# Attention of a hybrid block: one head or two heads to a step, with full-row or half-row rotary scores

## What was changed

A step now takes two key tiles of both heads of a pair, so that its scores fill PSUM banks 0 to 3 and its two outputs banks 4 and 5. The rotary query is 64 rows per head; both heads' stand in one 128-row tile `QR`, made once per pair from one projection, and the rotary scores are two half-row matmuls (rows 0 to 63 and 64 to 127), each into its head's bank. The rotation is done by GpSimd in six operations, and GpSimd also finishes all blocks but the last, from a copy `OC` of banks 4 and 5 that ScalarE writes. Keys are made in chunks of 512 in a ring, and the units are spread by a new rule. Denominators of both heads are inverted together. Places 0 and 2, whose stretch does not end at a multiple of 64, take their last key tile of 128 from the input as a "far" tile instead of their own columns. The warm-up matmuls of place 0 are removed. The split of the queries over the cores (`PLAN`) is the same. Of the functions shown above, only the new lines stand in the diff.

```diff
...
-        self.ltiles = [("own", t, min(128, self.e0 - t), 32 + t - s0) for t in range(own0, self.e0, 128)]
+        own1 = self.e0 if self.e0 % 64 == 0 else self.e0 // 128 * 128
+        self.ltiles = [("own", t, min(128, self.e0 - t), 32 + t - s0) for t in range(own0, own1, 128)]
         self.nown = len(self.ltiles)
-        self.ltiles += [("far", t, 128, None) for t in range(0, own0, 128)]
+        self.ltiles += [("far", t, 128, None) for t in list(range(0, own0, 128)) + list(range((own1 + 127) // 128 * 128, self.e0, 128))]
...
+        self.KC = [zsb(az, "KC%d" % i, [2, 512], BF16) for i in range(self.NKC)]
+        self.ACC = zsb(az, "ACC", [2, 512])
+        self.ls = zsb(az, "ls", [2, 512], F32R)
+        self.rl = zsb(az, "rl", [2, 512])
+        self.NOC = 2 if self.s0 == 0 else 1
...
+        def uses(p):
+            us = []
+            for g in range(NG):
+                due = p * SP_ + min(at[g], 2 * g)
+                us += [(due, 0, ("q", p, g, 0)), (due, 1, ("q", p, g, 1)), (due, 2, ("r", p, g))]
+            for c in range((self.eT + 3) // 4):
+                due = p * SP_ + next(i for i, x in enumerate(per) if x[1][-1][0] >= 4 * c)
+                us += [(due, 3, ("k", p, c, 0)), (due, 4, ("k", p, c, 1))]
+                us += [(due + t // 2, 5 + t, ("v", p, 4 * c + t)) for t in (0, 2) if 4 * c + t < self.eT]
+            return sorted(us)
...
-    if C.place == 0:
-        pe_warm(C, pe)
...
+def pe_half(C, pe, o, l, r, at, start):
+    return pe.e.matmul(o, l[at:at + 64], r[at:at + 64], start=start, stop=True, skip_group_check=True, tile_position=(at, 0))
...
+def pe_scores(C, pe, take, x):
+    T, V, A, P = C.T, C.V, C.A, C.P
+    p, g, ti, first, last = C.step(x)
+    a, b = C.GRP[g]
+    for h in range(2):
+        pe.wait_ge(*V.of("q", p, g, h))
+    for i, (j, off, m1) in enumerate(ti):
+        k_ = C.chunk(p, j // 4)
+        k0 = j % 4 * 128
+        for h in range(2):
+            take(2 * i + h, (A, ("exp", x, i)))
+            pe.wait_ge(*A.of("k", p, j // 4, h))
+            pe_mm(pe, C.psum[:, 2 * i + h, off:b - a], k_[:, h, k0:k0 + 128], C.QN[p % 2][:, h, a + off:b], True, False)
+    pe.wait_ge(*P.of("r", p, g))
+    r_ = C.QR[p % 2]
+    for i, (j, off, m1) in enumerate(ti):
+        k_ = C.K2[:, j * 128:j * 128 + 128]
+        pe_half(C, pe, C.psum[:, 2 * i, off:b - a], k_, r_[:, a + off:b], 0, False)
+        pe_half(C, pe, C.psum[:, 2 * i + 1, off:b - a], k_, r_[:, a + off:b], 64, False).then_inc(*T(("qk", x, i)))
...
+def pe_values(C, pe, take, x):
     T, V, A = C.T, C.V, C.A
+    p, g, ti, first, last = C.step(x)
+    w = C.blocks[g]
+    gb = C.gb_of[x]
+    if first:
+        free = (V, ("fin", gb)) if gb == C.NGB - 1 else (A, ("oc", gb))
+        take(4, free)
+        take(5, free)
+    for i, (j, off, m1) in enumerate(ti):
+        pe.wait_ge(*A.of("exp", x, i))
+        if m1 > off:
+            pe.wait_ge(*V.of("ms", x, i))
+        pe.wait_ge(*A.of("v", p, j // 2 * 2))
+        for h in range(2):
+            m = pe_mm(pe, C.psum[:, 4 + h, off:w], C.VH[p % 2][:, j, 128 * h:128 * h + 128], C.PT[2 * (x % 2) + i][:, h, off:w],
+                      first and i == 0, last and i == len(ti) - 1)
+    m.then_inc(*T(("pv", x)))
...
+            pe_scores(C, pe, take, x + 1)
         for u in C.units_at[x]:
             pe_unit(C, pe, take, u)
+        for kg, d, g in C.early_at.get(x, ()):
+            pe_a(C, pe, take, 0, kg, d, g)
+        pe_values(C, pe, take, x)
...
+    if kind == "s":
+        w = C.blocks[p % C.NG]
+        take(b_, (A, ("ln", p, u[2])))
+        pe.wait_ge(*V.of("ls", p))
+        pe_mm(pe, C.psum[:, b_, 0:w], C.onesr[:, :], C.ls[:, u[2], 0:w], True, True).then_inc(*T(u))
+        return
...
+    elif kind == "r":
+        a, b = C.GRP[u[2]]
+        if C.r_before(p, u[2]) is not None:
+            act.wait_ge(*P.of("r", *C.r_before(p, u[2])))
+        act.e.activation(out=C.raw[:, 0:b - a], in_=C.cut(b_, u[2]), func=AF.Copy, scale=1.0).then_inc(*A(u))
...
+        if x >= 2:
+            act.wait_ge(*T.of("pv", x - 2))
+        for i, (j, off, m1) in enumerate(ti):
+            act.wait_ge(*T.of("qk", x, i))
+            if x >= 2 and i < len(C.step(x - 2)[2]):
+                act.wait_ge(*V.of("sum", x - 2, i))
+            act.e.activation(out=C.PT[2 * (x % 2) + i][:, :, off:w], in_=C.psum[:, 2 * i:2 * i + 2, off:w], func=AF.Exp,
+                             scale=ATTN_SCALE).then_inc(*A(("exp", x, i)))
+        if x > 0:
+            for u in C.units_at[x - 1]:
+                act_evict(C, act, u)
+        gb = C.gb_of[x] - 1
+        if first and gb >= 0:
+            w = C.blocks[gb % C.NG]
+            act.wait_ge(*T.of("pv", x - 1))
+            if gb >= C.NOC:
+                act.wait_ge(*P.of("fin", gb - C.NOC))
+            act.e.activation(out=C.OC[gb % C.NOC][:, :, 0:w], in_=C.psum[:, 4:6, 0:w], func=AF.Copy, scale=1.0).then_inc(*A(("oc", gb)))
...
+def dve_sums(C, dve, x):
     T, V, A = C.T, C.V, C.A
+    p, g, ti, first, last = C.step(x)
     w = C.blocks[g]
     gb = C.gb_of[x]
+    for i, (j, off, m1) in enumerate(ti):
+        acc, pt = C.ACC[:, :, off:w], C.PT[2 * (x % 2) + i][:, :, off:w]
+        dve.wait_ge(*A.of("exp", x, i))
+        if m1 > off:
+            dve.wait_ge(*V.of("ms", x, i))
+        if first and i == 0:
+            if gb > 0:
+                dve.wait_ge(*V.of("ls", gb - 1))
+            dve.e.tensor_copy(out=acc, in_=pt).then_inc(*V(("sum", x, i)))
         else:
+            dve.wait_ge(*(V.of("sum", x, i - 1) if i else V.of("sum", x - 1, len(C.step(x - 1)[2]) - 1)))
+            dve_tt(dve, acc, acc, pt, ALU.add).then_inc(*V(("sum", x, i)))
+    if last:
+        dve.wait_ge(*V.of("sum", x, len(ti) - 1))
+        if gb > 0:
+            dve.wait_ge(*T.of("s", gb - 1, 1))
+        dve.e.tensor_copy(out=C.ls[:, :, 0:w], in_=C.ACC[:, :, 0:w]).then_inc(*V(("ls", gb)))
...
+    def after(u):
+        kind, p = u[:2]
+        if kind == "r":
+            a, b = C.GRP[u[2]]
+            w = b - a
+            pool.wait_ge(*A.of(*u))
+            pool.e.tensor_tensor(out=C.qt[:, 0, 0:w], in0=C.raw[:, 0:w], in1=C.CSQ[:, 0, a:b], op=ALU.mult).then_inc(*C.P())
+            for r in range(0, 128, 32):
+                o = r + 32 if r % 64 == 0 else r - 32
+                pool.wait_ge(*C.P.now())
+                pool.e.tensor_tensor(out=C.qt[o:o + 32, 1, 0:w], in0=C.raw[r:r + 32, 0:w], in1=C.CSQ[r:r + 32, 1, a:b], op=ALU.mult).then_inc(*C.P())
+            pool.wait_ge(*C.P.now())
+            if p >= 2:
+                x = C.last_x(p - 2, u[2])
+                pool.wait_ge(*T.of("qk", x, len(C.step(x)[2]) - 1))
+            pool.e.tensor_tensor(out=C.QR[p % 2][:, a:b], in0=C.qt[:, 0, 0:w], in1=C.qt[:, 1, 0:w], op=ALU.add).then_inc(*C.P(u))
...
+    def finish(gb):
+        p, g = divmod(gb, C.NG)
+        a, b = C.GRP[g]
+        gate = C.G[:, 2 * p:2 * p + 2, a:b]
+        pool.wait_ge(*A.of("inv", gb))
+        pool.e.tensor_tensor(out=C.rl[:, :, 0:b - a], in0=C.rl[:, :, 0:b - a], in1=gate, op=ALU.mult).then_inc(*C.P(("rg", gb)))
+        pool.wait_ge(*C.P.of("rg", gb))
+        pool.wait_ge(*A.of("oc", gb))
+        pool.e.tensor_tensor(out=gate, in0=C.OC[gb % C.NOC][:, :, 0:b - a], in1=C.rl[:, :, 0:b - a], op=ALU.mult).then_inc(*C.P(("fin", gb)))
...
-    for h in range(16):
-        cols = np.concatenate([h * 192 + ar(128), h * 192 + 128 + perm])
-        w_uq_t[h] = _tile_w(w_uq[0], cols, 8)
+    w_uq_t = np.empty((8, 128, 3072), np.float32)
+    for p in range(8):
+        h0, h1 = 2 * p * 192, 2 * p * 192 + 192
+        w_uq_t[p, :, :2048] = _tile_w(w_uq[0], np.concatenate([h0 + ar(128), h1 + ar(128)]), 8)
+        w_uq_t[p, :, 2048:] = _tile_w(w_uq[0], np.concatenate([h0 + 128 + ar(64), h1 + 128 + ar(64)]), 8)
...
```

More of the change, by code:

```diff
@@ L300, in place_tiles @@
+        self.rl = zsb(az, "rl", [2, 512])
+        self.NOC = 2 if self.s0 == 0 else 1
+        self.OC = [zsb(az, "OC%d" % i, [2, 512]) for i in range(self.NOC)]
+        self.raw = zsb(az, "raw", [512])
+        self.qt = zsb(az, "qt", [2, 512])
+        self.QN = [zsb(az, "QN%d" % i, [2, n], BF16) for i in range(2)]
+        self.QR = [zsb(az, "QR%d" % i, [n], BF16) for i in range(2)]
         self.PT = [zsb(az, "PT%d" % i, [2, 512], BF16) for i in range(4)]
-        self.ACC = [zsb(az, "ACC%d" % i, [2, 512]) for i in range(2)]
@@ L310, in place_tiles @@
         self.YA = zsb(oz, "YA", [16, nA], BF16)
-        wo_at = [Z_R + 4 * KB * i for i in (1, 2, 3, 0, 4, 5, 6)] + \
-            [Z_P + 32 * n + 4 * KB * i for i in range(2 if nA > 640 else 3)]
+        self.WE = 2 if nA > 640 else 3
+        wo_at = [Z_P + 32 * n + 4 * KB * i for i in range(self.WE)] + [Z_R + 4 * KB * i for i in (0, 4, 5, 6, 1, 2, 3)]
         self.WO = [sb("WO%d" % i, o, [2048], BF16) for i, o in enumerate(wo_at)]
@@ L336, in place_tiles @@
         self.XR = []
-        while len(self.XR) < 8 and max([b - a for a, b in xbz.left()] + [0]) >= 2048:
```

(139 more changed lines are left out.)

344 lines of the change are left out of this document (101 added, 243 removed).

## The computation

```python
# 2 sequences x 4096 tokens, D_MODEL 4096, 16 heads, nope 128, rope 64, value 128, CHUNK 64
xn   = rmsnorm(x, g_in)
proj = xn @ w_in                       # gB, gC, h, z_conv (2048 each), c_q 1024, c_kv 512, k_rope 64, z_attn 2048
y_conv = gB * conv3(gC * h) * silu(z_conv)
q      = rmsnorm(c_q, q_norm_g) @ w_uq        # per head 128 nope + 64 rope
kv     = rmsnorm(c_kv, kv_norm_g) @ w_ukv     # per head 128 nope key + 128 value
q_pe, k_pe = apply_rope(q_pe), apply_rope(k_rope)      # k_pe is shared by all heads
scores = (q_nope @ k_nope.T + q_pe @ k_pe.T) * 192 ** -0.5
mask   = key // 64 <= query // 64
attn   = softmax(where(mask, scores, -inf)) @ v
y      = concat(y_conv, attn * silu(z_attn))
return rmsnorm(x + y @ w_out, g_final)
```

## Baseline

| | us |
|---|---|
| time, median of 3 runs (lowest, highest) | 2558.36 (2548.76, 2892.23) |
| time of the profiled execution | 2541.56 |
| its span, core 7, the slowest of 8 | 2540.0 |
| spans of cores 0 to 3 | 2539.9, 2534.7, 2532.6, 2539.1 |
| spans of cores 4 to 7 | 2537.1, 2532.2, 2531.3, 2540.0 |
| core 7 busy: TensorE, VectorE, ScalarE, GpSimd | 2493.5, 1447.8, 996.7, 86.3 |
| mean granted TensorE clock, least and most of 8 cores | 0.994, 0.996 |

### Profiler output for the unedited kernel

One profiled execution on the slowest core, in us unless ns is written; L12 is line 12 of the kernel. 1 busy time (PEld: TensorE's weight loads), 2 busy tenths in 40 slices (PEclk: granted clock), 3 DMA queues, 4 the chain that ended last, 5 costly groups with the idle time before them and its releaser, 6 DMA issues.

```text
span 2540.0 us, 42745 instructions; the slowest of 8 cores (2531.3 to 2540.0 us)
## 1 busy us (share of the span) xinstructions
PE 2493.5 (98%) x14960; PEld 1366.7 (54%) x14960; DVE 1447.8 (57%) x2245; ACT 996.7 (39%) x1861; POOL 86.3 (3%) x162
## 2 busy tenths in 40 slices
PE   8989999999999999999999999999999999999998
PEld 4545555555555555555556555565556555445443
DVE  4557766666664656456534677666766678212414
ACT  7941000000001656201017777777777777010112
POOL 1000000000000111000000000100000000000000
PEclk9989999999999999999999999999999999999999
DMA  9926666666665677355555434525334002667995
GB/s 225 265 95 204 201 198 216 208 221 213 203 214 130 111 139 133 101 173 190 179 140 109 74 59 59 109 45 65 60 58 76 9 1 89 195 204 205 301 371 199
DMA packets 135027, 384.03 MB, mean 151 GB/s; under 512 B 14496, under 2 KB 37152, under 8 KB 134688
## 3 DMA queue, kind: packets, MB, share of 16 engines
q1 hardware_dynamic: 108416, 297.75, 36.5%
q0 software_dynamic: 24672, 80.37, 18.9%
q10 hardware_dynamic: 1728, 3.15, 0.3%
HBM read 444.21 MB, written 50.92 MB: 195 GB/s over the span
## 4 chain that ended last, share of the span: by engine, by line
PE 89%; DVE 4%; DMA 2%; ACT 2%; issue 1%; SPq 0%; ACTq 0%; DVEq 0%; POOLq 0%
PE ps L619 89%; DVE ACC_d L1263 1%; ACT uw_d L1028 1%; DMA stg_d<-w_in_t 1%; DMA ust<-w_in_t 1%; DMA XG<-x_own 1%; DVE ws_d L1263 0%; DVE HB_d L1263 0%; ACT HB_d L1244 0%; DVE QN_d L1263 0%; PE ps L778 0%; DVE TQ_d L1263 0%; ACT sq_d L1041 0%; SPq L1973 0%; ACT PT_d L1193 0%
## 5 line engine op out<-in xcount | busy, mean ns | idle before, releaser
L619 PE MATMUL ps<-XG,ws_d 128*128 128x384 bf16 (+2 forms) x4864 | 877.2, 343 | 3.5 <-DVE ws_d L1263 3.5
L619 PEld LDWEIGHTS ps<-XG,ws_d 128*128 128x128 bf16 x4864 | 476.1, 98 | 401.3 <-issue 6.4
L1263 DVE TENSOR_TENSOR ACC_d<-ACC_d,PT_d 128x768 f32<-128x768 f32 (+4 forms) x496 | 459.1, 931 | 132.5 <-ACT PT_d L1195 107.3
L1263 DVE TENSOR_TENSOR ws_d<-stg_d,g_in 128x1024 bf16<-128x1024 f32 x304 | 359.4, 1219 | 153.8 <-DMA stg_d<-w_in_t 153.7
L619 PE MATMUL ps<-QN_d,KH_d 128*128 128x384 bf16 (+3 forms) x976 | 325.6, 335 | 0.0
L619 PE MATMUL ps<-TQ_d,K_d 128*128 128x384 bf16 (+3 forms) x976 | 323.9, 335 | 0.0
L1195 ACT ACTIVATE PT_d<-ps 128x768 bf16<-128x768 f32 (+1 forms) x263 | 217.3, 832 | 116.8 <-PE ps L619 86.8
L619 PE MATMUL ps<-PT_d,VH_d 128*128 128x384 bf16 (+3 forms) x976 | 249.1, 335 | 7.1 <-DVE PT_d L1627 6.8
L619 PE MATMUL ps<-WC_d,xb_d 128*128 128x512 bf16 (+1 forms) x1664 | 210.8, 286 | 0.0
L619 PEld LDWEIGHTS ps<-WC_d,xb_d 128*128 128x128 bf16 x1664 | 105.5, 98 | 89.6
L619 PE MATMUL ps<-XG,uw_d 128*128 128x384 bf16 (+1 forms) x768 | 145.3, 350 | 8.4 <-DVE Pz_d L1333 2.6
(11 more groups left out here) (152 smaller groups left out, 2201.0 us busy)
## 6 DMA issues: line engine op xcount, KB each, us to landing
stg_d<-w_in_t SPq DMA_DIRECT2D x304, 512.0 KB, 4.7
WO_d<-wbf SPq DMA_DIRECT2D x128, 512.0 KB, 5.1
wbf<-w_out_t POOLq DMA_DIRECT2D x64, 512.0 KB, 13.5
xb_d<-x_tile POOLq DMA_DIRECT2D x52, 512.0 KB, 7.4
ust<-w_in_t SPq DMA_DIRECT2D x20, 512.0 KB, 12.8
wst_d<-w_ckv SPq DMA_DIRECT2D x16, 576.0 KB, 5.3
ust_d<-w_in_t SPq DMA_DIRECT2D x16, 512.0 KB, 13.1
WQ_d<-w_uq_t POOLq DMA_DIRECT2D x16, 512.0 KB, 5.5
```

The source lines that it names most:

```text
L619: return pe.e.matmul(o, l, r, start=start, stop=stop, skip_group_check=True)
L1263: return dve.e.tensor_tensor(out=o, in0=a, in1=b, op=op)
```

## Timing with the edit

About level: a run takes 0.43% more time than it did.

The changed kernel takes 2561.31 us (median of 20 runs, lowest 2555.38) against 2548.69 us (20 runs, lowest 2545.04) of the kernel before: ratio 1.0043, 95% interval 1.0034 to 1.0053, a small loss. A few executions of either lie far above because one die was slowed as a whole; they are left out of the ratio.

| core (place) | before, us | after, us | attention stage before | attention stage after |
|---|---|---|---|---|
| 0 (0) | 2539.9 | 2555.7 | 392.4 | 410.8 |
| 1 (1) | 2534.7 | 2550.3 | 574.7 | 587.5 |
| 2 (2) | 2532.6 | 2510.6 | 727.2 | 705.6 |
| 3 (3) | 2539.1 | 2518.4 | 839.0 | 809.9 |

A forecast was written before the change was run, and what follows sets the result against it. It took every core as TensorE-bound where the change acts, the slowest place setting the end: core 0, saving 55 us, ends 50 to 55 us earlier, near 2,487 us profiled, 2,495 us as timed; range 2,460 to 2,550.

The forecast's parts named there:

- The work saved: TensorE columns of rotary scores and rotary queries halve: 105 us saved on core 7, 55 us on core 0.
- Side by side costs nothing: Half-row matmuls run in pairs, so rotary scores halve: 83 us saved on core 7, 22 on core 0.
- On core 0, new waits of like size replace the old ones: Core 0's old waits for the finished gate, 22.1 us, go and new ones of like size come.
- GpSimd as the way to be slower: Rotary and finish operations over 2 us each pace core 0 at 50 us per pair: about 2,610 us; slower overall 0.13.
- Core 0 is the slowest: With places level within 9 us and least saved on core 0, it becomes slowest, ending 50 to 55 us earlier.
- The loop over the four score banks costs 20 to 40 us on the last place: On core 7 scores wait for the previous step's exponentials: loop 2.85 us against 3.0 of matmuls, idle only without units.
- Warm-up and far tile: On core 0 the key tile handled as far adds 2 us; the prediction gives no cost for removing the warm-up.

The follow-up runs named there:

- three other reliefs: Short rotation, denominators evicted first and query weights loaded once, added to the changed kernel without half rows: 2509.17 us against 2552.28.
- short rotation: Changed kernel with the four 32-row GpSimd operations (sine half) of each rotary unit left out: 2544.46 us.
- all four reliefs: Changed kernel with short rotation, one full-row matmul per half-row pair, denominators evicted first, query weights loaded once: 2509.17 us, ratio 0.9862 to the kernel before.

## Review

### Why the prediction was wrong

The prediction was 2495 us, range 2460 to 2550, with a gain of over 2% as the likeliest outcome. Measured were 2561.31 us against 2548.69, 0.4% slower.

The main cause of the outcome: the matmul work that the change saved was mostly spent again, in another way on each place, and the two places with the least to save, 0 and 1, set the end. Every step pays two switches of TensorE between full and half rows: with the switches taken out alone, the attention stage of core 3 shortened by 43.0 us and that of core 0 by 3.5. And each step of two heads hangs on slower engines: with four of GpSimd's six rotation operations left out alone, core 0's stage shortened by 25.1 us and core 3's not at all. On place 0 these two are not the whole: with both the kernel took 2541.29 us. With the denominators also evicted ahead of the exponentials and the query weights also loaded only once, core 0's stage took 346.1 us, 64.7 less than in the changed kernel and 9 more than the 337 that the forecast's 55 us promised.

- *The work saved.* The forecast counted 55 us of matmul columns on core 0 and 105 on the last place. The half-row pairs do run side by side. This step stands.
- *Side by side costs nothing.* This is the first step that failed: the forecast halved the rotary scores and put the change between full and half rows at nothing. It took the warm-up of the kernel before as proof, where four half-row matmuls of 512 columns took 0.53 us from start to start, as did two full-row ones. The columns in either case need 2 x 512 / 2.4 GHz = 0.43 us; each bout there was 0.11 us longer (an estimate from starts and columns), and the warm-up alternated between the modes. The changed kernel shows the same 0.11 us at either edge of a half-row bout on core 3, 496 times in the stage. Replacing each half-row pair by one full-row matmul of the same columns removed the gaps and gave 87 ns of stage per switch on core 3, 83 on core 2 and 66 on core 1. The page of the Trainium skill "TensorEngine Tiling (Array Packing)", section Key Properties, says that changing the tiling mode drains TensorE. The trace agrees, with a gap of 0.11 us at each change.
- *On core 0, new waits of like size replace the old ones.* This failed too. TensorE's idle time in the stage rose from 31.7 to 68.7 us, with 60.4 us of waits for the tile in which ScalarE inverts denominators. ScalarE in turn waited 28.2 us for GpSimd to finish a block. Most of the rest is ScalarE's own order, which takes denominators behind two exponentials: with the rotation shortened 32.2 us were left, and taking the denominators first brought them to 12.1, but the wait for the exponentials rose by 13.4.
- *GpSimd as the way to be slower.* It was named, priced at 2610 us if its operations took over 2 us each, and given too little weight. They took 1.1 to 1.4 us for the rotation and 1.8 to 2.0 for the finishing, and with its DMA issues GpSimd was busy in 311 of the stage's 411 us. That was enough to hold up place 0, since rotation and finishing are in one queue and ScalarE can't write the next denominators before the finishing: in the timeline TensorE stood for 5.07 us behind that chain. Moving the rotation to VectorE gave core 0 the same 26 us as shortening it (25.8 and 25.1 in the stage), but lengthened the stages of the other three places by 13 to 31. The price of 2610 was also wrong by its own terms: 50 us per pair where 41 were needed is 72 us over eight pairs, on a forecast of 2495, so 2567.
- *The granted clock.* The forecast had no term for it. Core 0 showed 1.00 in its stage before (2.4 GHz) and 0.91 after, with TensorE idle for 17% of it, not 8%. In and behind the stop of 5.07 us it was 0.63 to 0.64, so mostly the lower level of 1.2 GHz, after 1.00 before it. Two pairs of kernels with the same matmuls show the size: leaving out the four rotation operations took TensorE's busy time on core 0 from 342.7 us at a clock of 0.91 to 330.7 at 0.96, which is 12.0 of the 25.1 us gained; and without half rows the three other reliefs took it from 325.8 us at 0.92 to 308.6 at 0.98. No run changed the clock alone.
- *Core 0 is the slowest.* True, but the forecast looked at places 0 and 3 only. Place 1, with 80 us of columns saved by the same count (51 of rotary scores, 29 of rotary queries), became nearly as slow as place 0: its idle time rose from 4.4 to 46.2 us, and its switches cost another 23 (stage) to 37 us (TensorE's busy time), both read from the kernel without half rows. Its wait of 29.1 us for ScalarE's denominators was the same with the rotation shortened, so GpSimd was not what held it. Core 1 ended at 2550.3.
- *The loop over the four score banks costs 20 to 40 us on the last place.* Core 7 waited 12.3 us for the exponentials; its counterpart core 3 had 22 us of idle time in all. The step stands, with a smaller size. The forecast took 0.95 us for an exponential; the row that it named has a mean of 0.83 over mixed widths.
- *Warm-up and far tile.* 2 us was allowed for the tile; neither moved the start of a later stage on core 0.

The sums of the places don't close. On core 0, 55 us saved, 37 of new idle time and 17 of switches (TensorE's busy time fell by that much without half rows) leave 19 of the measured growth of 18.4 us without a term of their own. On core 1 the same sum (80, 42 and 37, growth 12.8) leaves 14, and on core 3 (105, 15 and 48, stage shorter by 29.1) 13. On core 0 the lower clock can account for the remainder, but cores 1 and 3 had 0.99 and 1.00; the cause there stays open.

What stays open too is how the rest of core 0 divides. With the short rotation alone TensorE still waited 32.2 us for ScalarE's denominators and 17.5 for the single query weight tile. Loading the weights once on top of the short rotation gave 9.4 us, and evicting the denominators first on top of it gave nothing; all four reliefs together gave 64.7 us. These limits are near one another, and each hides the next, so single shares don't add. The kernel with all four, at 0.9862 of the time before, leaves work out (the sine half of the rotation, the second head's rotary scores, seven of eight weight loads): it shows what held place 0, not that its time is to be had. It is no gain for every place either: the stages of cores 2 and 3 were 4 and 16 us longer than without half rows alone.

### What to carry to other kernels

Price a new matmul mode by the starts on both sides of its bout, not by its duration, and multiply by the number of bouts: half-row work pays only if a bout is long against 0.1 us at either edge. When work leaves the engine that bounds the kernel for one that was idle, add up that engine's queue per loop turn and follow what its last result frees; GpSimd, busy 76% of the stage, cost place 0 some 25 us here, about half of it through the lower clock that came with TensorE's stops. When the split over cores stays, do the sum for every place, since the one that saves least sets the time.

### What the runs showed of the hardware

VectorE is slower while GpSimd computes. The sums of VectorE (two operands in SBUF) of the same 128x768 form on core 3 took 958 ns before, 1231 after, and 973 with the short rotation. The groups of this one form on core 3, before, after and with the short rotation:

```profile
L1263 DVE TENSOR_TENSOR ACC_d<-ACC_d,PT_d 128x768 f32<-128x768 f32 x224 | 214.6, 958 | 115.5 <-ACT PT_d L1195 107.2 <-ACT PT_d L1193 2.1 <-ACT KH_d L1154 0.5
```

```profile
L1250 DVE TENSOR_TENSOR ACC_d<-ACC_d,PT_d 128x768 f32<-128x768 f32 x240 | 295.4, 1231 | 46.7 <-ACT PT_d L1186 28.4
```

```profile
L1250 DVE TENSOR_TENSOR ACC_d<-ACC_d,PT_d 128x768 f32<-128x768 f32 x240 | 233.5, 973 | 85.3 <-ACT PT_d L1186 71.6
```

In the timeline of core 3 two sums took 1.74 us with GpSimd idle, and five took 8.33 us, 1.67 each, while GpSimd ran the rotation:

```profile
1700.69 1.74 DVE L1250 TENSOR_TENSOR ACC_d<-ACC_d,PT_d 128x768 f32<-128x768 f32 x2
...
1707.86 8.33 DVE L1250 TENSOR_TENSOR ACC_d<-ACC_d,PT_d 128x768 f32<-128x768 f32 x5
```

```profile
1706.18 6.29 POOL L1770 TENSOR_TENSOR qt_d<-raw_d,CSQ_d 32x464 f32<-32x464 f32 x4
```

The Trainium skill's page "SBUF — State Buffer", section Who interferes with whom, says that a VectorE instruction with two SBUF inputs contends with a GpSimd instruction that reads SBUF. The traces agree, with 273 ns more per sum in the mean.

An operation of GpSimd on 32 rows cost almost what one on 128 rows did (1.24 and 1.38 us for the mixed widths of core 0), so a rotation in four pieces of 32 rows pays four times. The same 32x464 operation on core 3 took 1.43 us on GpSimd and 0.63 on VectorE.
